# A hybrid decoder layer on eight cores: three convolution blocks in two-parallel form, a bias table loaded later, a last tile normalized by parts

## The diff under test

Channel blocks 2, 3 and 4 hold their even and odd tokens in two contiguous halves. Each is convolved by three chains of half width: "A" applies the even taps to the even samples, "B" the odd taps to the odd samples, and "G" the sums of neighbouring taps to the sum of both halves; outputs of the even tokens are a sum and those of the odd tokens a difference of the three. The order of the chains and the slabs G5 and Q2 change places, and the ring becomes narrow at slab C0, ahead of C1. The write and reads of the bias table wait for the burst, and the identity load stands behind five `w_ada` chunks. The gate goes to HBM in rows of 16 elements. The last tile is added, squared, normalized and stored in parts, and the last passes of the other tiles are two entries of the schedule.

```diff
-NARROW = ("C", 1)
-CHAINS = [(0, 0), (1, 0), (0, 1), (1, 1), (3, 2), (2, 2), (4, 2), (6, 0), (5, 0), (7, 0), (5, 1), (7, 1), (6, 1)]
+NARROW = ("C", 0)
+CHAINS = [(0, 0), (1, 0), (0, 1), (1, 1)] + [(r, p) for r in (2, 3, 4) for p in ("B", "A", "G")] + [
+    (5, 0), (6, 0), (7, 0), (5, 1), (6, 1), (7, 1)]
+PAIRED = (2, 3, 4)
+LENGTH = dict(A=15, B=15, G=18)
 LIVE = 3
+LAST_DVE = [("NA",), ("EC", 0), ("NB",), ("NE",), ("EC", 1), ("ND",), ("LA",), ("LB",), ("LC",), ("LD",), ("LE",)]
+LAST_ACT = [("SA",), ("SB",), ("SC",), ("RT",)]
+LAST = {row[0] for row in LAST_DVE + LAST_ACT}
 FIRST = [("Ga", 0, 0), ("Gb", 0, 0)]
 SECOND = [("Gs", 0), ("Ga", 1, 0), ("Gb", 1, 0), ("Gs", 1), ("K", 0, 0, 0), ("K", 0, 1, 0), ("K", 0, 0, 2), ("K", 0, 1, 2)]
...
+    ahead_us = dict(S=0.4, TP=0.4, PV=0.4, LS=0.4, PW=4.0, PWk=4.0, conv=-0.6, VA=0.5, VB=0.5, FO=-0.6, FP=-0.6, MU=0.5)
...
+            e.wait_ge(s_unit, unit[BURST[-1]] + 1)
             e.dma_start(out=bass.AP(bsc_d, 0, [[QB * LB, 16], [LB, QB], [1, LB]]),
                         in_=bass.AP(Eb, 0, [[LB, 16], [0, QB], [1, LB]])).then_inc(d_bs, 16)
...
+            for n, lo, w in ((3, 0, 1024), (5, 1024, 512), (6, 1536, 512)):
+                e.wait_ge(s_lout, n)
+                e.dma_start(out=out_d.ap()[7 * 128:8 * 128, lo:lo + w], in_=tile_at(7, lo, w)).then_inc(d_last, 16)
...
-            e.dma_start(out=identb[:, :], in_=id_d.ap()).then_inc(d_id, 16)
...
+                    e.wait_ge(s_conv, conv_done(4, 2))
...
             x_load(2)
+            e.dma_start(out=identb[:, :], in_=id_d.ap()).then_inc(d_id, 16)
...
-            for t8 in range(8):
+            for t8 in range(7):
...
+                elif kind == "c0" and row[1] in PAIRED:
+                    r, part = row[1:]
+                    ub = uT[r % NU]
+                    cw = C_CW + r * 31
+                    if part == "G":
+                        e.wait_ge(s_conv, conv_no[(r, 15, "B")])
+                        e.wait_ge(s_pairw, 1)
+                        e.activation(out=sums_at(r, "G", 0, 512), in_=ub[:, ODD + 1:ODD + 513], func=AF.Identity,
+                                     scale=pairw[:, r - PAIRED[0], 0:1], bias=cpk[:, C_CB + r:C_CB + r + 1]).then_inc(s_c0, 1)
+                    else:
+                        e.wait_ge(s_dev, max(dve_ev[("glu", r, 0)], dve_ev[("gsb", r)], dve_ev[("glu", r, 1)]))
+                        u0, n, w0 = (1, 513, cw) if part == "A" else (ODD + 1, 512, cw + 1)
+                        e.activation(out=sums_at(r, part, 0, n), in_=ub[:, u0:u0 + n], func=AF.Identity,
+                                     scale=cpk[:, w0:w0 + 1]).then_inc(s_c0, 1)
...
+                elif kind in ("SA", "SB", "SC"):
+                    k = ("SA", "SB", "SC").index(kind)
+                    lo, w = ((0, 1024), (1024, 512), (1536, 512))[k]
+                    e.wait_ge(s_lstat, 1)
+                    e.wait_ge(s_ea, 15 + k)
+                    e.wait_ge(s_sq, 7)
+                    e.activation(out=rows(sq4, lo, w), in_=tile_at(7, lo, w), func=AF.Square, bias=l_negc[:, :],
+                                 accum_out=l_sq[:, k:k + 1]).then_inc(s_lsq, 1)
...
-                    e.wait_ge(d_bias, 256)
...
+                        if r in PAIRED:
+                            e.scalar_tensor_tensor(out=A(ub, c0 // 2, [[ODD, 2], [1, n // 2]]), in0=A(sg, 0, [[1, 2], [2, n // 2]]),
+                                                   scalar=1.0, in1=A(psf, pa, [[1, 2], [2, n // 2]]), op0=ALU.add,
+                                                   op1=ALU.mult).then_inc(s_dev, 1)
+                            continue
...
+                elif kind == "conv" and row[1] in PAIRED:
+                    r, j, part = row[1:]
+                    ub, cw = uT[r % NU], C_CW + r * 31
+                    if j == 1:
+                        e.wait_ge(s_c0, c0_no[(r, part)])
+                    else:
+                        e.wait_ge(s_conv, conv_no[(r, j - 1, part)])
+                    even, odd, both = sums_at(r, "A", 0, 513), sums_at(r, "B", 0, 512), sums_at(r, "G", 0, 512)
+                    if part == "A":
+                        e.wait_ge(s_pairw, 3 if r < 4 else 4)
+                        e.scalar_tensor_tensor(out=even, in0=ub[:, 1 + j:514 + j], scalar=cpk[:, cw + 2 * j:cw + 2 * j + 1],
+                                               in1=even, op0=ALU.mult, op1=ALU.add).then_inc(s_conv, 1)
+                    elif part == "B" and j < 15:
+                        e.scalar_tensor_tensor(out=odd, in0=ub[:, ODD + 1 + j:ODD + 513 + j],
+                                               scalar=cpk[:, cw + 2 * j + 1:cw + 2 * j + 2], in1=odd, op0=ALU.mult,
+                                               op1=ALU.add).then_inc(s_conv, 1)
+                    elif part == "B":
+                        e.wait_ge(s_pairw, 3 if r < 4 else 4)
+                        e.tensor_tensor(out=ub[:, ODD + 1:ODD + 528], in0=ub[:, ODD + 1:ODD + 528], in1=ub[:, 2:529],
+                                        op=ALU.add).then_inc(s_conv, 1)
+                    elif j < 16:
+                        w = pairw[:, r - PAIRED[0], j:j + 1] if j < 15 else cpk[:, cw + 30:cw + 31]
+                        e.scalar_tensor_tensor(out=both, in0=ub[:, ODD + 1 + j:ODD + 513 + j], scalar=w, in1=both,
+                                               op0=ALU.mult, op1=ALU.add).then_inc(s_conv, 1)
+                    elif j == 16:
+                        e.tensor_tensor(out=both, in0=both, in1=odd, op=ALU.subtract).then_inc(s_conv, 1)
+                    elif j == 17:
+                        e.wait_ge(s_conv, conv_no[(r, 15, "A")])
+                        e.tensor_tensor(out=A(vT, r * T + 1, [[2, 512]]), in0=both, in1=sums_at(r, "A", 1, 512),
+                                        op=ALU.subtract).then_inc(s_conv, 1)
+                    else:
+                        e.scalar_tensor_tensor(out=A(vT, r * T, [[2, 512]]), in0=sums_at(r, "A", 0, 512),
+                                               scalar=cpk[:, C_CB + r:C_CB + r + 1], in1=odd, op0=ALU.add, op1=ALU.add
+                                               ).then_inc(s_conv, 1)
...
+                elif kind == "FP":
+                    t8, hf = row[1] // 2, row[1] % 2
+                    i2, lo = t8 % 2, hf * 1024
                     e.wait_ge(s_og, 4 * t8 + 2)
-                    for hf in range(2):
-                        lo = hf * 1024
-                        e.scalar_tensor_tensor(out=tile_at(t8, lo, 1024), in0=tile_at(t8, lo, 1024),
-                                               scalar=sd[:, i2:i2 + 1], in1=rows(lnb_bc, lo, 1024), op0=ALU.mult,
-                                               op1=ALU.add).then_inc(s_og, 1)
+                    e.scalar_tensor_tensor(out=tile_at(t8, lo, 1024), in0=tile_at(t8, lo, 1024),
+                                           scalar=sd[:, i2:i2 + 1], in1=rows(lnb_bc, lo, 1024), op0=ALU.mult,
+                                           op1=ALU.add).then_inc(s_og, 1)
...
+                elif kind == "EC":
+                    k = row[1]
+                    lo = 1024 + k * 512
+                    e.wait_ge(s_em, 31 + k)
+                    e.scalar_tensor_tensor(out=tile_at(7, lo, 512), in0=tile_at(7, lo, 512), scalar=float(ALPHA),
+                                           in1=rows(tg_sb[1], k * 512, 512), op0=ALU.mult, op1=ALU.add,
+                                           accum_out=l_sum[:, k:k + 1]).then_inc(s_ea, 1)
...
+                elif kind in ("LA", "LC"):
+                    lo = 0 if kind == "LA" else 1024
+                    e.wait_ge(s_lstat, 6)
+                    e.wait_ge(s_lsq, 1 if kind == "LA" else 3)
+                    e.scalar_tensor_tensor(out=tile_at(7, lo, 1024), in0=tile_at(7, lo, 1024), scalar=l_mean[:, :],
+                                           in1=rows(lng_bc, lo, 1024), op0=ALU.add, op1=ALU.mult).then_inc(s_lout, 1)
+                elif kind in ("LB", "LD", "LE"):
+                    lo, w = dict(LB=(0, 1024), LD=(1024, 512), LE=(1536, 512))[kind]
+                    if kind == "LB":
+                        e.wait_ge(s_lrt, 1)
+                        e.reciprocal(out=l_sd[:, :], in_=l_sd[:, :]).then_inc(s_lout, 1)
+                    e.wait_ge(s_lout, 2 if kind == "LB" else 4)
+                    e.scalar_tensor_tensor(out=tile_at(7, lo, w), in0=tile_at(7, lo, w), scalar=l_sd[:, :],
+                                           in1=rows(lnb_bc, lo, w), op0=ALU.mult, op1=ALU.add).then_inc(s_lout, 1)
...
```

More of the change, by code:

```diff
@@ L24 @@
 NU = 4
-UW = T + 32
+UW = T + 40
+ODD = 529
 NWB = 3
@@ L117, in next_bank, with length @@
         return ring["next"] % (2 if row[0] == "pe" and units.index(row[1]) >= narrow else 4)
+    def length(p):
+        return LENGTH.get(p, 30)
     def taps_done(r):
-        return [("conv", r, 30, p) for rr, p in CHAINS if rr == r]
+        return [("conv", r, length(p), p) for rr, p in CHAINS if rr == r and p not in ("A", "B")]
```

(86 more changed lines are left out.)

55 lines of the change are left out of this document (46 added, 9 removed).

## The program it belongs to

```python
mod = (silu(c) @ w_ada + b_ada)[:, None, :]              # shift, scale, gate
h = x * (1.0 + scale) + shift
q, k, v, g_attn, glu_a, glu_b, g_conv = split(h @ w_in)
y_attn = banded_sink_attention(q, k, v, rel_bias, sinks) * silu(g_attn)   # window 128, T5 bias
u = glu_a * sigmoid(glu_b)                               # 1024 channels
u = causal_depthwise_conv(u, conv_w, width=31) + conv_b
u = silu(layer_norm(u, conv_ln_g, conv_ln_b))            # over channels
y_conv = (u @ w_pw + b_pw) * silu(g_conv)
y = concatenate([y_attn, y_conv], -1) @ w_out            # 2048 -> 2048
out = layer_norm(ALPHA * x + gate * y, ln_g, ln_b)
```

## Baseline

| | before |
|---|---|
| time, median of 3 (range) | 684.93 us (684.87 to 686.43) |
| profiled execution: time, and span of its slowest core | 685.32 us, 683.8 us |
| busy: TensorE, VectorE, ScalarE | 533.2 us (78%), 486.6 us (71%), 307.5 us (45%) |
| chain that ended last | PE 56%, DMA 20%, issue 8%, ACT 8%, DVE 5% |
| waits of TensorE for `w_ada` chunks (15) | 101.3 us |
| bias table: landing of the write; of each read (median) | 384 KB, 28.1 us; 16 x 20 KB, 15.6 us |
| first four projection matmul groups on tokens 512 to 1023 (the burst) end | 173.5 us |
| last matmul ends; last VectorE operation ends | 664.4 us; 675.2 us |

### Profiler output for the unedited kernel

How to read it: one execution, slowest core, us unless ns; L and a number is a source line. 1 busy time by engine, 2 the same in 40 slices (tenths; PEclk the granted TensorE clock), 3 DMA queues, 4 the chain that set the end, 5 groups by cost and what they waited for, 6 DMA issues and landing times.

```text
span 683.8 us, 11342 instructions; the slowest of 8 cores (679.7 to 683.8 us)
## 1 busy us (share of the span) xinstructions
PE 533.2 (78%) x3691; PEld 268.0 (39%) x3746; DVE 486.6 (71%) x741; ACT 307.5 (45%) x683; POOL 53.9 (8%) x95
## 2 busy tenths in 40 slices
PE   0111115289999999999999999999986999999980
PEld 0111112145444448554455545444432444444430
DVE  1000000069999978999999999999998888567773
ACT  1111101136312158636997988999577045012111
POOL 2211112101000100000000000000210000000000
PEclk9999999579999999999999999999997999999995
DMA  8999999999953874338369645377999940355422
GB/s 141 191 189 191 191 187 188 190 244 173 169 96 63 129 119 64 61 62 125 62 103 158 101 82 90 59 121 97 74 169 227 203 130 12 134 163 184 124 88 96
DMA packets 21784, 89.76 MB, mean 131 GB/s; under 512 B 4288, under 2 KB 5472, under 8 KB 14944
## 3 DMA queue, kind: packets, MB, share of 16 engines
q0 software_dynamic: 13712, 76.58, 62.6%
q1 hardware_dynamic: 8016, 12.46, 6.9%
HBM read 139.00 MB, written 8.79 MB: 216 GB/s over the span
## 4 chain that ended last, share of the span: by engine, by line
PE 56%; DMA 20%; issue 8%; ACT 8%; DVE 5%; POOL 0%; DVEq 0%; ACTq 0%; POOLq 0%
PE psf L691 33%; PE psf L872 15%; DMA wb<-wada 14%; DMA wres<-wslabs 3%; DVE vT L1104 2%; DMA wb<-wslabs 2%; PE psf L735 2%; ACT P L959 2%; PE psf L841 1%; PE psf L801 1%; ACT Pb L969 1%; PE psf L789 1%; ACT L959 1%; PE psf L702 1%; ACT PT L976 1%
## 5 line engine op out<-in xcount | busy, mean ns | idle before, releaser
L1104 DVE SCALAR_TENSOR_TENSOR vT<-uT,cpk,vT 128x512 f32<-128x512 f32 (+1 forms) x390 | 316.1, 871 | 4.2 <-ACT vT L935 1.0
L691 PE MATMUL psf<-hT,wb 128*128 128x512 bf16 (+1 forms) x1310 | 259.2, 351 | 4.6 <-DMA wb<-wslabs 1.6
L691 PEld LDWEIGHTS psf<-hT,wb 128*128 128x128 bf16 x1344 | 115.2, 98 | 132.2 <-issue 6.2
L691 PE MATMUL psf<-chl,wb 128*128 128x2 bf16 x768 | 23.4, 164 | 101.3 <-DMA wb<-wada 101.3
L1052 DVE COPY mtmp<-psf 128x2 f32<-128x2 f32 x16 | 2.5, 159 | 121.7 <-PE psf L691 121.7
L889 ACT ACTIVATE hT<-xst,modT,s1T 128x640 bf16<-128x640 f32 (+1 forms) x32 | 26.5, 864 | 113.1 <-DVE s1T L1057 80.9
L691 PEld LDWEIGHTS psf<-chl,wb 128*128 128x128 bf16 x768 | 22.3, 101 | 106.2 <-issue 104.8
L872 PE MATMUL psf<-woutb,yTa 128*128 128x512 bf16 x249 | 59.9, 379 | 1.5 <-DVE sgcT L1165 1.2
L872 PE MATMUL psf<-woutb,sgcT 128*128 128x512 bf16 x251 | 59.7, 379 | 0.3
L959 ACT ACTIVATE P<-psf,nm 128x161 f32<-128x161 f32 x128 | 48.7, 396 | 4.5 <-DVE nm L1112 4.2
L1021 ACT ACTIVATE sq<-vT,nmean 128x2048 bf16<-128x2048 f32 x7 | 14.0, 2000 | 79.2 <-DVE nmean L1200 79.2
(11 more groups left out here) (103 smaller groups left out, 525.5 us busy)
## 6 DMA issues: line engine op xcount, KB each, us to landing
wb<-wada POOLq DMA_DIRECT2D x24, 1024.0 KB, 20.0
wb<-wslabs POOLq DMA_DIRECT2D x19, 1024.0 KB, 10.9
woutb<-wout POOLq DMA_DIRECT2D x16, 512.0 KB, 18.9
vT<-xs SPq DMA_DIRECT2D x7, 1024.0 KB, 7.7
out<-vT POOLq DMA_DIRECT2D x7, 1024.0 KB, 4.6
xst<-xT POOLq DMA_DIRECT2D x8, 640.0 KB, 24.3
xst<-xT POOLq DMA_DIRECT2D x8, 512.0 KB, 29.0
wres<-wslabs POOLq DMA_DIRECT2D x2, 1024.0 KB, 26.4
```

Source lines behind the costliest of these rows:

```text
L691: ins = e.matmul(out, lhsT=l, rhs=r, start=(i == 0), stop=(i == len(pairs) - 1))
L1104: e.scalar_tensor_tensor(out=acc[:, lo:lo + n], in0=ub[:, 2 + j + lo:2 + j + lo + n], scalar=cpk[:, C_CW + r * 31 + j:C_CW + r * 31 + j + ...
```

## A guess before measuring

After the start the kernel was taken to be bound by TensorE (busy 97.59 us of 100), with VectorE at 95.49 beside it. The terms summed as 684.9 - 3.5 - 8.5 - 4 + 6.5 = 675.4 us, range 665 to 683.

## On the chip

Change in run time: +0.6%.

| | before | after |
|---|---|---|
| time, median (range) of 5 runs each | 685.47 us (684.87 to 686.43) | 689.24 us (688.75 to 692.15) |
| ratio of after to before, 95% interval | | 1.006 (1.0037 to 1.0084) |
| profiled execution: time, span of its slowest core | 685.32, 683.8 us | 689.47, 687.9 us |
| burst ends (slowest core) | 173.5 | 170.7 |
| last projection unit ends | 507.9 | 519.4 |

The changed kernel is 0.6% slower; 675.4 us was forecast. The last five rows of the table split the difference: -2.8 us up to the burst's end, +14.3 from there to the last unit, -11.9 from there to the output projection, +11.4 within that projection, -6.9 behind its last matmul; the sum is +4.1 us, the difference of the two spans.

A forecast was written before the change was run, and what follows sets the result against it.

The forecast's parts named there:

- The start: Up to 118 us, where DMA sets the pace: the bias table's 0.7 MB leave this stretch, about 3.5 us saved.
- The bias table: After the burst (173.5 us): write and reads estimated at 27 us in all; TensorE runs to 194, then stalls 6.5 us.
- The middle: From about 508.5 to 531 us, last taps gate the layer norm: some 12 us lost, 8.5 us expected back.
- The taps: Three blocks' convolution on VectorE: 144 half-width operations, 98.5 us against 112.2, so the taps end 13.7 us sooner.
- The end: Behind TensorE's stop at 664.4 us: statistics by parts and a last store of a quarter take off about 4 us.
- The rival: Bias table takes 52 us as in the start: TensorE stalls 31 us, time 700 us; chance of a slower kernel 0.12.

## Looking back

### Why the prediction was wrong

The main cause of the slower time is the bias table loaded late. ScalarE takes the table up in a fixed place of its order, ahead of the evictions of Q (its copies of the query results out of PSUM, without which TensorE has no free bank), and the table was not there: on the slowest core TensorE stood 12.5 us. With the load put back to its early place, and nothing else, the changed kernel took 0.9896 of the time before instead of 1.006, 11 us less; with the load left late and only ScalarE's first use of it moved behind those evictions, 0.9895; and with the late load alone put into the kernel before, that kernel took 1.0181, 12.4 us more. Two steps of the forecast make up its miss of 13.8 us in about equal parts. The late table was to cost 6.5 us, and the stretch with its stall grew by 14.3; the middle was to give 8.5 us back, and gave 0.5. Point by point:

- **The start, 3.5 us sooner: right, 2.8 measured.** The projection's burst (its first four matmul groups on tokens 512 to 1023) ended at 170.7 us instead of 173.5. (0.7 MB at 183 GB/s is 3.8 us rather than 3.5.)
- **The bias table, a stall of 6.5 us: the mechanism right, the size half.** The table was forecast 27 us after the burst; it was usable after 31.8 us on the slowest core (202.5) and some 23 us on its neighbour (193.2). TensorE stalled 12.5 and 3.6 us, and the time follows the slowest of eight cores. Of the 6 us missing on the slowest core 4.8 are the later table; ScalarE's copy of it and the first eviction, 1.4 us ahead of TensorE's restart, were left out of the forecast. The estimate of 27 us came from landing times of the loaded start, and took the median of the 16 reads (15.6 us) where the last one counts (27.4 us): from the write's issue to the last read's landing that start took 63.8 us, not 52. The trace showed two parts: the write, 13.4 to 16.3 us over the cores, and 16 reads, issued over 7.3 us on the slowest core, of which those ahead of the next slab load landed in some 1.7 us and the three behind it in 5.7 to 9.2 us. The write was not under a light load: the burst's end also released two 512 KB loads of output weights, and on every core the write landed 0.2 to 0.4 us after the second of them; a run without those two loads was not made. The slab load is released by TensorE's own progress, some 21 us after the burst, so that on the slowest core a write only 1.4 us longer than its neighbour's went with a table 9 us later. The Trainium skill says in "DMA: Bandwidth & Descriptors", section "Queues, rings and completion order", that each DMA engine goes round its queues a whole packet at a time. The trace agrees with it: the small reads of one queue landed in 1.7 us alone and in 5.7 to 9.2 us beside the slab load of the other.
- **The middle, 8.5 us back: this step failed.** The argument was that faster taps and the earlier narrow ring let other units cover the statistics. The hole did close: from the last projection unit to the output projection it took 19.2 us instead of 31.1. But 11.4 us came back within the output projection, 9.2 of them as a wait for the last five loads of its weights. Those loads start when the last unit ends, share full DMA queues (share 1.00 to 1.03) with earlier weight loads, the gate's broadcast and tiles of x, and end 33 us after that unit in the kernel before and 31 in the changed one. Two causes ended the same hole, the normalization and, 1 us short of it, the weights, and only the one that ended last was counted. Leaving out the five loads made the kernel with the early bias 11.1 us faster (683.31 to 672.25).
- **The taps, 13.7 us sooner: right for VectorE, wrong for the path.** The operations cost the 0.75 us mean they had, and all taps together kept VectorE busy for 302.4 us instead of 316.1. But with the bias early and the taps as before, all else kept, the gap ahead of the pointwise projection was just as short (3.5 us against 13.1 before); paired taps were worth 4.1 us, and 6.5 us where the weight loads were left out.
- **The end, 4 us: right in kind, too small.** From the last matmul to the end it took 12.5 us instead of 19.4; 5.5 of the 6.9 us are the store behind the last VectorE operation (8.6 to 3.1 us). With the bias early and the taps as before this stretch took 15.1 us: 4.3 us came without the paired taps, near the forecast, and the rest with them.
- **The rival, 700 us if the table takes as long as in the start:** its mechanism, a table that lands late enough to cost the whole gain, is what happened, with 31.8 us in place of 52. The sum of the forecast with the measured terms in place of its own is 684.9 - 2.8 + 12.5 - 0.5 - 6.9 = 687.2 us, near the 689.2 measured; the -0.5 is the middle's -11.9 and +11.4, and some 1.8 us of the rest is in the +14.3 us between the burst and the last unit against a stall of 12.5.

The change with its bias table early was a gain of 1.0%, about what is gained behind the last matmul; the middle gives next to nothing.

### What to carry to other kernels

When a load is moved later, find its first use in the order of the engine that consumes it, not the moment at which the result is needed: here the first scores were formed at 238 us in the kernel before, but ScalarE asked for the table near 178 in the changed one, with the evictions behind it. Ask also what else the moment waited for releases: here two weight loads went out with the write. A hole on the busiest engine may have more than one cause of the same length; where DMA is full through the hole, ask when the next stage's weights land before counting on closing it. On eight cores a wait that hangs on which of two transfers is first has to be costed at its worse outcome, since one core is enough.

### What the runs showed of the hardware

- Of two neighbouring cores one fell behind. In all five executions of the changed kernel exactly one core of each of the pairs 0/1, 2/3, 4/5 and 6/7 was the slower, by 9 to 16 us, and not always the same one. Of the 11.4 us between cores 0 and 1 in the profiled execution, 8.6 were there at the last projection unit (519.4 against 510.8). With the bias early the profiled execution still had it (679.6 and 672.4, 681.7 and 673.0), but in two of the other three both cores of some pair were behind (681.8 and 680.7, 678.6 and 680.1). Without the last five weight loads cores 0 and 1 stood at 671.1 and 670.5, and no pair was further apart than 4.3 us in the profiled execution and 5.9 in the others. That full DMA queues are the reason is not shown, and what decides within the pair was not tried.
- The stall cost more than its length. TensorE's granted clock on core 0, in windows of the stall and of the restart:

```profile
190.00:194.00 4.00, 1.45 (x7) 0.48 (x5) 4.00 (x8) 0.00 (x0) 0.53 (x1) 1.00 0.31 50
194.00:198.00 4.00, 0.00 (x0) 0.00 (x0) 4.00 (x8) 0.00 (x0) 0.00 (x0) 0.51 0.92 142
202.00:206.00 4.00, 2.10 (x6) 0.73 (x7) 0.00 (x0) 2.69 (x5) 0.00 (x0) 0.50 0.00 0
206.00:208.00 2.00, 2.00 (x7) 0.76 (x6) 0.00 (x0) 0.00 (x0) 0.00 (x0) 0.58 0.00 0
208.00:210.00 2.00, 2.00 (x11) 0.90 (x10) 0.00 (x0) 0.00 (x0) 0.00 (x0) 1.00 0.00 0
```

The clock is full as TensorE comes to a stand, 0.50 (the lower level, 1.2 GHz) when it starts again, and full again from 208 us: about 4 us at half rate, 2 us lost.
